# A causal convolution of width 31: three channel tiles moved whole to TensorE, as matmuls with matrices built earlier

## The chip, the cores and the metric

The program runs on one core of a Trainium2 chip. The metric is the device time of one execution in microseconds (us), lower is better. The engines work side by side, each through its own instructions in order, and wait on each other by semaphores: TensorE (PE in the profile; its weight loads are PEld), VectorE (DVE), ScalarE (ACT), GpSimd (POOL) and SyncE (SP, which here only issues transfers).

## The reference

The input x has 256 time steps of 1024 channels, all in float32. Two layers follow each other:

```
layer 0: h = x + even_mixer(rmsnorm(x))          # short convolution and a gated recurrence, w_in, w_out
         h = h + (silu(n @ w1) * (n @ w3)) @ w2  # the gated block, n = rmsnorm(h)
layer 1: u = glu(rmsnorm(h) @ w_pw1 + b_pw1)     # 256 x 1024
         u = causal_depthwise_conv(u, w_dw) + b_dw        # 31 taps per channel
         u = silu(layernorm(u)) @ w_pw2 + b_pw2
         h = h + u
         h = h + moe_swiglu(rmsnorm(h))          # 2 of 8 experts per token
out = rmsnorm(h)
```

The change is in the middle of layer 1. For channel c and time t the convolution is b_dw[c] + the sum over tap = 0..30 of w_dw[tap, c] * u[t + tap - 30, c], with zeros ahead of the first step.

## The kernel before

**Weights.** All weights come in units of 1 MB, 128 partitions of 2048 values: 14 of w_in, 4 of w_out, 22 of w1 and w3, 11 of w2, 8 of pw1 (units 51 to 58), 4 of pw2 (units 59 to 62), then 42 for each expert. SP loads them in this order into a ring of six buffers, `raw` (line 340); it asks for unit k once unit k - 6 is split. For each unit ACT writes the rounded part `w_hi` (`split_hi`, line 316) and VectorE the rest `w_lo` (`split_lo`, line 323), into rings of three. TensorE multiplies with each pair of parts, three matmuls per product. ACT and VectorE call the split of unit k + 2 `tick(k)`, and what stands between two ticks in an engine's program is executed between them: this order, written out by hand, is the schedule.

**Layout.** Behind pw1 the channels lie in eight tiles c = 0..7 of 128 partitions, the 256 time steps along the row. `glu[:, c, :]` holds u with 30 zeros ahead of it (`PAD`).

**pw1 and the gate.** The loop runs over j = 0..3, two units each (lines 382 on TensorE, 664 on ACT, 998 on VectorE). In step j TensorE makes the values and the gates of tiles 2j and 2j + 1 in two banks of PSUM, ACT the sigmoids, and VectorE multiplies them into `glu` (line 1006), which raises `glu_done`.

**The convolution** is shared out by tile and tap, by `OWN_TAPS` (line 36):
- Tiles 0, 2, 4 and 6 belong to VectorE: one instruction per tap, multiplying a shifted row of `glu` by the tap's weight and adding to a sum in PSUM (`conv_taps`, line 985). `DVE_ORDER` (line 50) staggers the tiles, since each tap waits for the last tap of its tile.
- Tiles 1, 3, 5 and 7 belong to ACT and POOL: ACT multiplies (`make_products`, line 648) into a ring of eight products, POOL adds them up (line 520), staggered by `MADE_ORDER`.
- Tiles 4 to 7 keep only 29, 8, 20 and 1 of their taps there. The other 66 taps are done by TensorE: ACT scales the identity by the tap's weight into one of eight `diag` buffers (line 681), and TensorE multiplies it with the shifted `glu` (line 1392), adding up in PSUM.

The products and taps are spread between the ticks of pw1; the rest follows pw1, the diagonals alternating with the last products on ACT.

**After it** ACT copies VectorE's sums to `dwc` (line 691), VectorE adds the parts of the shared tiles (line 1021), TensorE transposes all tiles to time by channel (line 1402), VectorE takes the statistics of the layer norm (line 1026) and POOL the root; VectorE normalizes, TensorE transposes back (line 1409), ACT applies SiLU and VectorE and ACT split. pw2 follows (line 1413). The nine matmuls of `spin(9, 0)` (line 1405) compute nothing that is used; they keep TensorE at work over the statistics.

**POOL** does the roots of the norms (`norm`, line 456), loads their weight rows and does part of the recurrence's decays. Between its norms ahead of the gated block and behind it, it has nothing to do.

Of the kernel before, what the change touches and what calls it, by code (L numbers as in the profile page):

```python
# [7 lines left out]
P = 128  # L8
# [10 lines left out]
T = 256  # L19
# [16 lines left out]
OWN_TAPS = [CONF_K] * 4 + [29, 8, 20, 1]  # L36
SHARED = [c for c in range(KD) if OWN_TAPS[c] < CONF_K]
PE_TAPS = [(c, tap) for c in SHARED for tap in range(OWN_TAPS[c], CONF_K)]
DIAGS = 8


def tap_order(odd, start):


    tiles = range(odd, KD, 2)
    steps = [(start[i] + tap, c, tap) for i, c in enumerate(tiles) for tap in range(OWN_TAPS[c])]
# [10 lines left out]
RAW = 6  # L57
# [8 lines left out]
DENSE = U_PW2 + N_PW2  # L66
CHUNKS = FE // 512
# [33 lines left out]
def build_program(nc, x, ev_norm_mix, ev_w_in, ev_conv_w, hgrn_lower_bounds, ev_gnorm, ev_w_out,  # L101
# [3 lines left out]
    with ExitStack() as ctx:  # L105
# [56 lines left out]
        diag = sb("diag", [P, DIAGS, P])  # L162
# [18 lines left out]
        glu = work[:, 0:KD * (T + PAD)].rearrange("p (c t) -> p c t", c=KD)  # L181
        dwc = work[:, 2304:4352].rearrange("p (c t) -> p c t", c=KD)
# [21 lines left out]
        diag_ready = sem("diag_ready")  # L204
        diag_used = sem("diag_used")
# [101 lines left out]
        pw1, pw2 = od_w_pw1[0], od_w_pw2[0]  # L307

# [46 lines left out]
        def conv_sum(c):  # L355

            return ps[:, (0, 1, 2, 5)[c // 2], 0:T]

        def shared_sum(c):

            return ps[:, (3, 7)[(c - SHARED[0]) // 2], T * (c % 2):T * (c % 2 + 1)]

        def step_of(order, c):

            return order.index((c, OWN_TAPS[c] - 1)) + 1

        def taps_until(c):

            return PE_TAPS.index((c, CONF_K - 1)) + 1
# [5 lines left out]
        def _(sp):  # L375
# [3 lines left out]
            for k in range(N_IN):  # L379
# [11 lines left out]
                if k == 2:  # L391
                    sp.dma_start(mask_rows, const_masks).then_inc(masks_in, 16)
                    sp.dma_start(gnorm_row[:, :], ev_gnorm[0:1, :].to_broadcast([P, P])).then_inc(gnorm_in, 16)
                    sp.dma_start(router[:, :, :], od_router[0].rearrange("(k p) e -> p k e", p=P)).then_inc(router_in, 16)
            for j in range(N_OUT):
# [56 lines left out]
        def _(pool):  # L452
# [14 lines left out]
            pool.memset(mhalf[:, :], -0.5).then_inc(zeroed, 1)  # L467
            pool.wait_ge(zeroed, 1)
# [42 lines left out]
            load_row(od_norm_mix[0:1, :])  # L511
            norm(2)
# [1074 lines left out]
```

## Time and profile before

| | us |
|---|---|
| median of 3 runs | 1473.82 (1473.3 to 1475.4) |
| the profiled execution | 1474.48 |
| its span in the trace | 1472.7 |

| engine | busy us | share |
|---|---|---|
| PE | 1435.4 | 97% |
| PEld | 1231.6 | 84% |
| DVE | 1184.8 | 80% |
| ACT | 961.4 | 65% |
| POOL | 102.0 | 7% |

A row of the trace names the engine, the line of the kernel, the operation and the tiles it writes and reads; "x6" is how many instructions were merged into the row. A plain fp32 matmul appears as two records. The idle time ahead of an instruction stands in brackets with what ended it. Times count from the start of the span, so they are compared with the span, not with the median.

### The profile page before, as it was taken

The page shows a single profiled execution, that of the slowest core. Times are in us where ns is not written, and L with a number is a line of the kernel's source. Part 1 is how long each engine was busy: PE and PEld are TensorE (multiplying, and loading weights), DVE is VectorE, ACT ScalarE, POOL GpSimd, SP SyncE. Part 2 cuts the span into 40 slices and gives each one's busy share as a digit, 9 for nine tenths or more (in the row PEclk, how much of TensorE's full clock was granted, in tenths as well). Part 3 has the DMA queues.
Part 4 walks back from the last instruction along what each step waited for, and adds up shares of the span by engine and source line. Part 5 has one row for each costly group of instructions (what it writes and reads, how often), then busy time and mean ns, then how long its engine had stood idle before and what let it go on. Part 6 is the DMA issues. An engine that isn't in the chain of part 4 may idle for free.

```text
span 1472.7 us, 18631 instructions
## 1 busy us (share of the span) xinstructions
PE 1435.4 (97%) x7580; PEld 1231.6 (84%) x7581; DVE 1184.8 (80%) x946; ACT 961.4 (65%) x799; POOL 102.0 (7%) x125
## 2 busy tenths in 40 slices
PE   7999999999899899999999999999999999999997
PEld 6998999989777788888888888888888888888885
DVE  4776655546975898899899899889989989988996
ACT  5544443435785677777777777777777767777774
POOL 0320000002960000000000000000000000000000
PEclk9999999999999999999999999999999999999999
DMA  9644565554403599999999999999999999999993
GB/s 289 217 138 158 158 190 182 197 184 148 156 17 128 200 359 361 383 362 374 336 352 357 381 376 351 362 350 362 359 383 364 353 360 362 349 366 386 360 361 140
DMA packets 203017, 425.91 MB, mean 289 GB/s; under 512 B 7682, under 2 KB 52866, under 8 KB 202930
## 3 DMA queue, kind: packets, MB, share of 16 engines
q1 hardware_dynamic: 202066, 421.56, 80.5%
q0 software_dynamic: 864, 3.15, 0.6%
q8 instruction: 60, 0.98, 0.3%
q14 instruction: 27, 0.22, 0.0%
HBM read 423.63 MB, written 1.05 MB: 288 GB/s over the span
## 4 chain that ended last, share of the span: by engine, by line
PE 90%; ACT 3%; DVE 2%; POOL 2%; issue 1%; DMA 1%; SPq 0%; POOLq 0%; DVEq 0%; ACTq 0%
PE ps L1218 28%; PE ps L1220 28%; PE ps L1219 28%; PE ps L1523 2%; POOL work L520 2%; ACT diag L681 1%; DMA raw<-in_ev_w_in 1%; PE ps L1292 1%; PE ps L1276 1%; PE ps L1452 1%; ACT xs L660 1%; PE ps L1453 1%; PE ps L1466 0%; PE ps L1467 0%; DVE w_lo L326 0%
## 5 line engine op out<-in xcount | busy, mean ns | idle before, releaser
L326 DVE TENSOR_TENSOR w_lo<-raw,w_hi 128x2048 fp32r<-128x2048 f32 x399 | 914.4, 2294 | 180.5 <-ACT w_hi L321 178.6
L321 ACT ACTIVATE w_hi<-raw 128x2048 fp32r<-128x2048 f32 x399 | 763.9, 1916 | 250.2 <-PE ps L1220 237.8
L1218 PE MATMUL ps<-w_hi,xT_hi 128*128 128x512 f32 (+1 forms) x960 | 373.6, 389 | 1.4 <-DVE xT_lo L1102 1.4
L1220 PE MATMUL ps<-w_hi,xT_lo 128*128 128x512 f32 (+1 forms) x960 | 367.8, 383 | 0.0
L1219 PE MATMUL ps<-w_lo,xT_hi 128*128 128x512 f32 (+1 forms) x960 | 367.1, 382 | 0.0
L1218 PE MATMUL ps<-w_hi,act_hi 128*128 128x512 f32 x600 | 235.4, 392 | 3.0 <-DVE act_lo L1038 1.8
L1219 PE MATMUL ps<-w_lo,act_hi 128*128 128x512 f32 x600 | 234.2, 390 | 0.0
L1220 PE MATMUL ps<-w_hi,act_lo 128*128 128x512 f32 x600 | 234.2, 390 | 0.0
L1218 PEld LDWEIGHTS ps<-w_hi,xT_hi 128*128 128x128 f32 x960 | 180.5, 188 | 36.9 <-DVE w_lo L326 2.3
L1220 PEld LDWEIGHTS ps<-w_hi,xT_lo 128*128 128x128 f32 x960 | 180.4, 188 | 36.1
L1219 PEld LDWEIGHTS ps<-w_lo,xT_hi 128*128 128x128 f32 x960 | 180.7, 188 | 33.4
L1218 PE MATMUL ps<-xT_hi,w_hi 128*128 128x256 f32 x640 | 183.6, 287 | 5.1 <-DVE w_lo L326 2.4
L1219 PE MATMUL ps<-xT_lo,w_hi 128*128 128x256 f32 x640 | 182.4, 285 | 0.0
L1220 PE MATMUL ps<-xT_hi,w_lo 128*128 128x256 f32 x640 | 182.4, 285 | 0.0
L1218 PEld LDWEIGHTS ps<-w_hi,act_hi 128*128 128x128 f32 x600 | 113.1, 188 | 26.4 <-DVE act_lo L1038 2.1
L1220 PEld LDWEIGHTS ps<-w_hi,act_lo 128*128 128x128 f32 x600 | 113.0, 188 | 23.8
L1219 PEld LDWEIGHTS ps<-w_lo,act_hi 128*128 128x128 f32 x600 | 113.1, 189 | 22.7
L1218 PEld LDWEIGHTS ps<-xT_hi,w_hi 128*128 128x128 f32 x640 | 124.3, 194 | 6.3 <-DVE w_lo L326 2.3
L1219 PEld LDWEIGHTS ps<-xT_lo,w_hi 128*128 128x128 f32 x640 | 124.2, 194 | 0.0
L1220 PEld LDWEIGHTS ps<-xT_hi,w_lo 128*128 128x128 f32 x640 | 124.2, 194 | 0.0
L462 POOL TENSOR_SCALAR ms<-ss 128x1 f32<-128x1 f32 x10 | 2.3, 231 | 1228.4 <-ACT xs L548 1228.4
L520 POOL TENSOR_TENSOR work<-work,xs 128x256 f32<-128x256 f32 x67 | 60.2, 913 | 26.2 <-ACT xs L660 23.6
(209 smaller groups left out, 909.2 us busy)
## 6 DMA issues: line engine op xcount, KB each, us to landing
raw<-in_od_moe_w SPq DMA_DIRECT2D x336, 1024.0 KB, 7.1
raw<-in_ev_ffn_w SPq DMA_DIRECT2D x33, 1024.0 KB, 5.3
raw<-in_ev_w_in SPq DMA_DIRECT2D x14, 1024.0 KB, 9.7
raw<-in_od_w_pw SPq DMA_DIRECT2D x12, 1024.0 KB, 5.2
raw<-in_ev_w_out SPq DMA_DIRECT2D x4, 1024.0 KB, 4.8
h<-in_x SPq DMA_DIRECT2D x2, 512.0 KB, 3.9
out<-xs SPq DMA_DIRECT2D x4, 256.0 KB, 2.2
row<-in_ev_norm_mix POOLq DMA_DIRECT2D x1, 512.0 KB, 6.7
```

Of the source, the lines that this page charges most:

```text
L321: act.activation(hi_unit(k), raw[:, k % RAW, :], ACT.Copy).then_inc(hi_done, 1)
L326: dve.tensor_tensor(lo_unit(k), raw[:, k % RAW, :], hi_unit(k).bitcast(F32), ALU.subtract).then_inc(lo_done, 1)
L520: pool.tensor_tensor(dwc[:, c, :], dwc[:, c, :], prod[:, step % PRODUCTS, :], ALU.add).then_inc(pool_step, 1)
L660: ins = act.activation(prod[:, step % PRODUCTS, :], glu[:, c, tap:tap + T], ACT.Copy, scale=wt)
L681: act.activation(diag[:, n % DIAGS, :], ident, ACT.Copy, scale=vecT[:, c, V_DW + tap:V_DW + tap + 1]).then_inc(diag_ready, 1)
L1218: pe.matmul(into, a_hi, b_hi, start=start, stop=False)
L1219: pe.matmul(into, a_hi, b_lo, start=False, stop=False)
L1220: return pe.matmul(into, a_lo, b_hi, start=False, stop=stop)
L1276: pe.matmul(ps[:, bank, 0:256], ident, cst[:, 0:256], start=True, stop=True)
L1292: ins = pe.matmul(ps[:, 4 + t, P * hd:P * (hd + 1)], a[:, at], b[:, at], start=True, stop=True)
L1452: pe.matmul(to, xs_hi[:, t, ch], which, start=t == 0, stop=False)
L1523: ins = pe.transpose(ps[:, 4, P * b:P * (b + 1)], moe_p[(c - 1) % 2][:, P * b:P * (b + 1)], ident)
```

## The change

Tiles 0, 2 and 4 stay with VectorE and tiles 1 and 3 with ACT and POOL, now with all 31 taps. Tiles 5, 6 and 7 go to TensorE with all their taps. Each is cut into two halves q of 64 channels, and TensorE's 128 rows hold 64 channels at the odd-phase and the even-phase time steps. `feed[:, q, :]` holds a half tile so arranged. One matmul then treats two taps at once, for two output phases: a half tile is the sum of 16 matmuls (`SHIFTS`) with 128 x 128 matrices, of which each has up to four diagonals of 64 taps' weights. The result `halves` has the channels at odd and even time steps in the two halves of the partitions. The other tiles' transposes and the layer norm's output follow that order of time (even and odd steps apart), and ACT's SiLU puts it back.

The matrices of one half tile, 16 x 128 x 128, are 1 MB, the size of a unit. They are made from the taps early on: at the start four DMAs bring the taps into rows (33 rows: taps shifted by one for the second phase, and the bias), TensorE transposes them behind unit 2, and VectorE copies them out behind the split of unit 5. Under the gated block POOL multiplies them into pieces of 128 x 512, in two buffers, and stores them to DRAM. Behind the units of pw1, SP loads these six matrices into the ring in place of units 59 to 64, which are those that come next and now wait for the half tile that frees the buffer.

In the last step of pw1, unit 60 is split later than before, behind the gates on VectorE and behind four products on ACT.

```diff
-OWN_TAPS = [CONF_K] * 4 + [29, 8, 20, 1]
+DVE_TILES, MADE_TILES, PE_TILES = [0, 2, 4], [1, 3], [5, 6, 7]
+HALVES = 2 * len(PE_TILES)
+SHIFTS = (CONF_K + 1) // 2
-DVE_ORDER = tap_order(0, [0, 18, 33, 44])
-MADE_ORDER = tap_order(1, [0, 15, 29, 30])
+DVE_ORDER = tap_order(DVE_TILES, [0, 18, 33])
+MADE_ORDER = tap_order(MADE_TILES, [0, 15])
...
         def split_hi(act, k, turn=0):
-            act.wait_ge(landed[k % RAW], 16 * turn + 16 * (k // RAW + 1))
+            act.wait_ge(landed[k % RAW], 16 * turn + 16 * (k // RAW + (2 if k >= U_PW2 else 1)))
...
         def load(sp, k, src, turn=0):
-            if k >= RAW:
+            if isinstance(turn, int) and U_PW2 <= RAW * turn + k < U_PW2 + RAW:
+                sp.wait_ge(half_done, RAW * turn + k - U_PW2 + 1)
+            elif k >= RAW:
                 sp.wait_ge(lo_done, RAW * turn + k - RAW + 1)
```

SP, behind the load of unit 2 and behind those of pw1:

```diff
+                    for odd in range(2):
+                        sp.dma_start(spread[1 - odd:CONF_K + 1 - odd, :, odd, :],
+                                     od_w_dw[0][:, first:].rearrange("r (q c) -> r q c", q=HALVES)).then_inc(taps_in, 16)
+                        sp.dma_start(spread[CONF_K + 1:TAP_ROWS, :, odd, :],
+                                     od_b_dw[0:1, first:].rearrange("r (q c) -> r q c", q=HALVES)).then_inc(taps_in, 16)
...
+            for q in range(HALVES):
+                k = U_PW2 + q
+                sp.wait_ge(lo_done, k - RAW + 1)
+                for b in range(2):
+                    sp.wait_ge(mats_out[b], 16 * 2 * (q + 1))
+                sp.dma_start(raw[:, k % RAW, :], mats[q]).then_inc(landed[k % RAW], 16)
```

POOL, between the norms ahead of the gated block and behind it:

```diff
+            for n in range(4 * HALVES):
+                q, i = n // 4, n % 4
+                if n >= 2:
+                    pool.wait_ge(mats_out[n % 2], 16 * (n // 2))
+                pool.tensor_tensor(mat_ring[:, n % 2, :].rearrange("p (i c) -> p i c", i=8),
+                                   pair_ident[:, :].unsqueeze(1).to_broadcast([P, 8, P // 2]),
+                                   pair_taps[:, q, 8 * i:8 * (i + 1)].unsqueeze(2).to_broadcast([P, 8, P // 2]),
+                                   ALU.mult).then_inc(mats_made, 1)
+                pool.wait_ge(mats_made, n + 1)
+                pool.dma_start(mats[q][:, 512 * i:512 * (i + 1)], mat_ring[:, n % 2, :]).then_inc(mats_out[n % 2], 16)
```

ACT, the steps of pw1 and what follows:

```diff
             for j in range(N_PW1 // 2):
+                last = j == N_PW1 // 2 - 1
                 tick(U_PW1 + 2 * j)
                 if j:
-                    make_products(7)
-                tick(U_PW1 + 2 * j + 1)
+                    make_products(5 if last else 7)
+                if not last:
+                    tick(U_PW1 + 2 * j + 1)
...
-            for n, (c, tap) in enumerate(PE_TAPS):
...
+            make_products(4)
+            tick(U_PW2 - 1)
+            make_products(4)
+            copy_sum(0)
+            make_products(4)
+            copy_halves(5)
             make_products(len(MADE_ORDER) - made[0])
+            copy_sum(2)
+            copy_halves(6)
+            copy_halves(7)
+            copy_sum(4)
```

VectorE, the gate of tiles 5, 6 and 7, and the end of the last step:

```diff
+                    for half in range(2):
+                        at = slice(64 * half, 64 * (half + 1))
+                        for odd in range(2):
+                            every = slice(T * m + odd, T * (m + 1), 2)
+                            ins = dve.scalar_tensor_tensor(feed[64 * odd:64 * (odd + 1), 2 * (c - PE_TILES[0]) + half, PAD // 2:],
+                                                           ps[at, bank, every], vecT[at, c, V_BA:V_BA + 1],
+                                                           sg[j % 2][at, every], ALU.add, ALU.mult)
...
+            conv_taps(18 * j, 9)
+            tick(U_PW2 - 1)
             conv_taps(18 * j + 9)
-            for c in SHARED:
```

TensorE, behind pw1 (the left-out lines are the transposes of tiles 0 to 3, the 12 of half tiles with 64 rows each, and those of tile 4):

```diff
+            for q in range(HALVES):
+                k = U_PW2 + q
+                if q % 2 == 0:
+                    pe.wait_ge(glu_done, PE_TILES[q // 2] + 1)
+                pe.wait_ge(landed[k % RAW], 16 * (k // RAW + 1))
+                for n in range(SHIFTS):
+                    ins = pe.matmul(half_sum(q), raw[:, k % RAW, P * n:P * (n + 1)], feed[:, q, n:n + P],
+                                    start=n == 0, stop=n == SHIFTS - 1)
+                ins.then_inc(half_done, 1)
...
+            pe.wait_ge(pool_step, len(POOL_ORDER))
+            pe.wait_ge(half_copied, 2)
+            pe.wait_ge(conv_copied, 2)
...
+            pe.wait_ge(half_copied, 3)
...
+            pe.wait_ge(conv_copied, 3)
...
             spin(9, 0)
```

## Rows read from the trace of the kernel before

**Rows 1.** The page: the span in 40 slices, busy tenths of the DMA engines.

```profile
DMA  9644565554403599999999999999999999999993
```

**Rows 2.** Windows: us, busy us and (instructions) of PE, PEld, DVE, ACT, POOL; PEclk; DMA.

```profile
347.00:394.40 47.40, 46.78 (x384) 46.20 (x384) 41.72 (x62) 33.54 (x55) 30.26 (x30) 1.00 0.48 167
394.40:400.70 6.30, 0.00 (x0) 0.00 (x0) 5.60 (x11) 4.45 (x8) 6.30 (x8) 0.71 0.49 166
400.70:432.30 31.60, 31.56 (x132) 25.02 (x132) 24.83 (x60) 31.34 (x97) 23.29 (x31) 0.95 0.11 34
```

**Rows 3.** Timeline of TensorE around the convolution: start us, us, engine, line, operation.

```profile
394.07 0.28 PE L1220 MATMUL ps<-xT_hi,w_lo 128*128 128x256 f32 x1
400.73 31.56 PE L1392 MATMUL ps<-work,diag 128*128 128x256 f32 x132 [6.38 <-ACT diag L681]
432.66 1.10 PE L1402 MATMUL ps<-cst,work 128*128 128x128 f32 x8 [0.36 <-POOL work L520]
...
435.03 4.05 PE L1276 MATMUL ps<-cst 128*128 128x256 f32 x18
439.28 1.09 PE L1409 MATMUL ps<-cst,xs 128*128 128x128 f32 x8 [0.20 <-DVE xs L1033]
```

**Rows 4.** Timeline of VectorE: taps, gates, waits and statistics.

```profile
368.00 4.68 DVE L994 SCALAR_TENSOR_TENSOR ps<-work,vecT,ps 128x256 f32<-128x256 f32 x9
...
401.99 0.87 DVE L1006 SCALAR_TENSOR_TENSOR work<-ps,vecT,work 128x256 f32<-128x256 f32 x2
...
409.62 16.02 DVE L994 SCALAR_TENSOR_TENSOR ps<-work,vecT,ps 128x256 f32<-128x256 f32 x40
432.64 1.41 DVE L1021 TENSOR_TENSOR work<-work,ps 128x256 f32<-128x256 f32 x4 [7.00 <-ACT work L691]
433.97 2.48 DVE L1026 BATCH_NORM_STATS2 lnst<-ps 128x6 f32<-128x512 f32 x4
```

**Rows 5.** Windows, a stretch of the gated block.

```profile
180.00:240.00 60.00, 60.00 (x502) 60.00 (x501) 31.84 (x21) 24.50 (x21) 0.00 (x0) 1.00 0.56 179
```

**Rows 6.** Timeline of POOL: a norm, and adds in pw1.

```profile
340.46 0.18 POOL L462 TENSOR_SCALAR ms<-ss 128x1 f32<-128x1 f32 x1 [187.50 <-ACT xs L548]
...
388.83 4.24 POOL L520 TENSOR_TENSOR work<-work,xs 128x256 f32<-128x256 f32 x6
```

**Rows 7.** Groups by line and form: busy us and mean ns of one, idle before.

```profile
L500 POOL TENSOR_TENSOR xs<-cross_off,work 128x512 f32<-128x512 f32 x1 | 1.0, 1049 | 6.0 <-PE ps L1292 6.0
```

**Rows 8.** DMA issues from 320 to 470 us: count, KB each, median us to landing.

```profile
raw<-in_od_moe_w SPq DMA_DIRECT2D x7, 1024.0 KB, 5.0
row<-in_od_b_pw POOLq DMA_DIRECT2D x1, 512.0 KB, 3.7
```

**Rows 9.** Timeline at the start: TensorE's transposes, VectorE's split of unit 3.

```profile
22.56 0.69 PE L1321 MATMUL ps<-cst,work 42*128 42x42 f32 x8
...
34.54 2.29 DVE L326 TENSOR_TENSOR w_lo<-raw,w_hi 128x2048 fp32r<-128x2048 f32 x1
```

**Rows 10.** Timeline of ACT in pw1's last step: split of unit 59, products.

```profile
390.79 1.90 ACT L321 ACTIVATE w_hi<-raw 128x2048 fp32r<-128x2048 f32 x1
392.59 1.69 ACT L660 ACTIVATE xs<-work,vecT 128x256 f32<-128x256 f32 x4
```

**Rows 11.** Timeline of TensorE: eight fp32 matmuls of 128 columns.

```profile
57.22 1.95 PE L1292 MATMUL ps<-xs 128*128 128x128 f32 x16
```

**Rows 12.** The chain that ended last, 360 to 400: start us, us, what.

```profile
371.81 0.75 POOL work L520
...
372.69 2.78 POOL work L520
```

**Rows 13.** Line 864: durations in ns, smallest, median, largest, over eight levels.

```profile
L864 DVE TENSOR_TENSOR xs<-xs,ps x8: 673/681/682, 54.2 to 108.4; 128x512 f32<-128x512 f32 x8
```

**Rows 14.** Windows of 1 us in TensorE's idle stretch and behind it.

```profile
396.40:397.40 1.00, 0.00 (x0) 0.00 (x0) 1.00 (x4) 0.65 (x3) 1.00 (x3) 0.81 0.66 145
...
403.70:404.70 1.00, 1.00 (x5) 0.82 (x5) 1.00 (x4) 0.80 (x3) 1.00 (x3) 0.92 0.88 272
```

More of the change, by code:

```diff
@@ L32, with tap_order @@
 PAD = CONF_K - 1
-OWN_TAPS = [CONF_K] * 4 + [29, 8, 20, 1]
[L37 to L46, printed above, removed]
+DVE_TILES, MADE_TILES, PE_TILES = [0, 2, 4], [1, 3], [5, 6, 7]
+SLICED = 5
+HALVES = 2 * len(PE_TILES)
+SHIFTS = (CONF_K + 1) // 2
+FEED = (T + PAD) // 2
+TAP_ROWS = CONF_K + 2
+def tap_order(tiles, start):
+    steps = [(start[i] + tap, c, tap) for i, c in enumerate(tiles) for tap in range(CONF_K)]
     return [(c, tap) for _, c, tap in sorted(steps)]
-DVE_ORDER = tap_order(0, [0, 18, 33, 44])
-MADE_ORDER = tap_order(1, [0, 15, 29, 30])
+DVE_ORDER = tap_order(DVE_TILES, [0, 18, 33])
+MADE_ORDER = tap_order(MADE_TILES, [0, 15])
 POOL_ORDER = [(c, tap) for c, tap in MADE_ORDER if tap]
@@ L66 @@
 DENSE = U_PW2 + N_PW2
+assert HALVES == RAW and P * SHIFTS == UNIT
 CHUNKS = FE // 512
@@ L203, in build_program @@
         tile_done = sem("tile_done")
-        diag_ready = sem("diag_ready")
-        diag_used = sem("diag_used")
+        rows_zeroed = sem("rows_zeroed")
+        taps_in = sem("taps_in")
+        taps_turned = sem("taps_turned")
+        taps_ready = sem("taps_ready")
+        ident_paired = sem("ident_paired")
+        mats_made = sem("mats_made")
+        mats_out = [sem(f"mats_out{b}") for b in range(2)]
+        half_done = sem("half_done")
+        half_copied = sem("half_copied")
         pool_step = sem("pool_step")
@@ L981, in _ @@
             dve.memset(glu[:, :, 0:PAD], 0.0)
+            dve.memset(feed[:, :, 0:PAD // 2], 0.0)
             turned_lo(2, 0)
@@ L1386, in _ @@
                 by_channel(U_PW1 + 2 * j + 1, 5 + 2 * (j % 2))
-            for n, (c, tap) in enumerate(PE_TAPS):
-                first = tap == OWN_TAPS[c]
-                if first:
-                    pe.wait_ge(glu_done, c + 1)
-                pe.wait_ge(diag_ready, n + 1)
-                pe.matmul(shared_sum(c), diag[:, n % DIAGS, :], glu[:, c, tap:tap + T],
-                          start=first, stop=tap == CONF_K - 1).then_inc(diag_used, 1)
-            for half in range(2):
-                if half == 0:
-                    pe.wait_ge(pool_step, step_of(POOL_ORDER, 3))
-                    pe.wait_ge(conv_copied, 2)
-                else:
-                    pe.wait_ge(conv_step, len(DVE_ORDER) + len(SHARED))
-                for t in range(TT):
-                    for c in range(4):
-                        ins = pe.transpose(ps[:, 4 + 2 * t + half, P * c:P * (c + 1)],
-                                           dwc[:, 4 * half + c, P * t:P * (t + 1)], ident)
-                    ins.then_inc(conv_turned, 1)
+            for q in range(HALVES):
+                k = U_PW2 + q
[6 more added lines that the diff above has]
+                ins.then_inc(half_done, 1)
@@ L1405, in _ @@
+            pe.wait_ge(conv_copied, 3)
+            for t in range(TT):
+                turn_tile(4, t).then_inc(conv_turned, 1)
             spin(9, 0)
```

114 lines of the change are left out of this document (72 added, 42 removed).

## The prediction

> **What bounds the kernel now.** I read the page first. Nearly the whole span is TensorE working through weights, and the slices show one place where transfers all but stop (the 0) [rows 1]. The stage table shows why [rows 2]: the pointwise projection pw1 keeps TensorE busy to 394.4 us; then TensorE does nothing for 6.3 us; then comes the convolution, 400.7 to 432.3, with ACT busy all of it. TensorE's timeline dates the edges: the last matmul of pw1 starts at 394.07, the first diagonal one at 400.73 [rows 3]. In the convolution ACT is the bound, with diagonals and products in turn: VectorE has finished its taps at 425.6 (409.62 + 16.02) and stands 7.0 us until ACT's copies [rows 4]. The stage ends with four stats instructions, at 433.97 + 2.48 = 436.45 us [rows 4]. Behind it stand normalization, transposes, SiLU, split and pw2, which stay. So the question is what happens to 436.45, and whether anything earlier moves.
>
> **Parts with little effect.** Under the gated block POOL makes 24 pieces of 128x512, each multiplied and stored. TensorE works in every us of that block [rows 5], so this costs nothing while POOL is done before its next normalization at 340.46 us; ahead of that it stands idle for 187.5 [rows 6]. That leaves 7.8 us a round. The nearest row with a broadcast operand of this size takes 1.05 us [rows 7], and a transfer of POOL's queue, twice the size, landed in 3.7 [rows 8]; a round is under 6 even if the two buffers don't overlap. Taken as 0; without the cover, 24 us for each us by which a round passes 7.8.
>
> At the start, six transposes of 33 rows stand on TensorE behind unit 2. Eight like them took 0.69 [rows 9], so 0.5 us, which I count in full. The four small DMAs ahead of load 3 push that load back, and with it VectorE's split of unit 3, which ends at 34.54 + 2.29 = 36.8 [rows 9]. The copy of the taps stands on VectorE behind a split that is two units ahead. I take +0.5; bounds 0 and +2.
>
> The matrices take the buffers in which units 59 to 64 lay (four of pw2, two of the experts). The last is asked for when unit 58 is split, and then pw1 still has a unit to go; 5 us suffice for a landing [rows 8]. That costs nothing, but it moves those six loads: each now waits for a half tile on TensorE.
>
> **The wait that this adds.** In pw1's last step ACT and VectorE still split unit 59, as now (ACT at 390.79) [rows 10]. But unit 59 is now loaded only after the first half tile is multiplied, and TensorE gets to that only after all of pw1. Both engines run in order, so behind this split stand, on ACT, the products that feed POOL and the sigmoids of tiles 6 and 7; on VectorE, 48 taps and the gates of tiles 6 and 7; and behind those gates four of the six half tiles. In numbers:
> - pw1 ends at 394.35 (394.07 + 0.28). The first half tile is 16 fp32 matmuls of 128 columns; 8 such, as 16 records, took 1.95 us [rows 11], 0.112 a record, so 32 records are 3.6: 397.95.
> - One megabyte landed in 5.0 us with little ahead of it [rows 8]: 403.0. (By the Trainium skill, "SBUF — State Buffer", section "The DMA setup-cost knee", a transfer takes about 2 us plus its bytes at 436 GB/s, an estimated 4.4 us here, and the sum would be 0.6 less. The trace disagrees with that.)
> - ACT splits in 1.90 [rows 10]: 404.9. So ACT and VectorE stand some 12 us.
>
> **POOL after the wait.** There are 60 adds (67 before). By 391 ACT has made 35 products, two of them first taps that need no add. So 33 adds can run, and POOL stops near 395. From 405.4 come 27 more. Adds whose tiles take turns go at 0.70 (6 in 4.24) [rows 6]; adds of one tile alone, each waiting for the last, start 0.88 apart (371.81, 372.69) [rows 12]. The order leaves 12 of the first kind and, with two tiles 15 apart, 15 of the second: 8.4 + 13.2 = 21.6. An add that meets a VectorE split took 2.78 instead of 0.75 [rows 12]; two splits come, 2.0 each, less a little: 405.4 + 21.6 + 3.9 = 430.9. ACT keeps ahead of this: 4 products took 1.69 [rows 10].
>
> **VectorE after the wait.** Interleaved taps cost 0.40 (16.02 / 40); taps of one tile alone 0.52 (4.68 / 9) [rows 4]. Three tiles are now staggered instead of four, so the last 15 taps belong to tile 4 alone. From 404.9: split 2.4 to 407.3 (2.29 unhindered [rows 9]); 9 taps 3.7; the gates of tiles 6 and 7 as eight pieces of 64x128; 9 taps 3.6; the second split 2.4; 15 taps 6.0; 15 lone taps 7.8. A gate piece isn't in the trace. Two whole gates took 0.87 [rows 4], 0.43 each; half the elements give from 0.21 to the whole 0.43, and I take 0.27, as part of it is fixed. With 2.2 for the eight the taps end at 433.0 and tile 4's copy at 433.5. Bounds of the eight, 1.7 and 3.5: -0.5 and +1.3. So VectorE, not POOL, ends the stage.
>
> The pieces read PSUM at every second element. The trace has such a read: of VectorE's eight multiplies with PSUM the first level takes every second element and the others blocks, and all last 673 to 682 ns [rows 13]. The Trainium skill, "SBUF — State Buffer", section "Door 1: The DMA port swizzle", gives PSUM lines of two fp32 values and says that non-contiguous access slows matmuls significantly. If this held for VectorE, the eight would cost an estimated 1.1 us more and the sum would be +1.6 instead of +0.5; the trace speaks against it.
>
> **The tail.** TensorE finishes half tile 1 at 401.6, idles to the gate at 412, ends the other four near 428.2 (64 x 0.224 = 14.3, and 1.6 for a low clock), and idles again to 430.9. The clock rows show what an idle does: after pw1 the granted clock fell from 1.0 by 397.4, and the half clock (1.2 of 2.4 GHz) stayed over the idle and the first diagonals until about 404 [rows 14]. Before, diagonals ran up to the transposes; now they may run at half clock. At full, 8 transposes take 1.10 [rows 3], the 12 half ones 1.0 (0.086 each, as rows 9): both are done by 433.0, while VectorE is at its taps; tile 4's two follow its copy. The stats then run on VectorE from 433.0 to 435.6: -0.9. At half clock the transposes end near 435.3, the stats near 436.6; and the fill of nine matmuls behind them, which takes 4.05 us [rows 3] and was done 0.2 before the next transposes (439.28), runs over by 1 to 1.5. That makes +0.9; with the whole fill at half clock, +2.8. I take the middle of -0.9 and +0.9: 0.
>
> **Sum.** Start +0.5, stage 0: +0.5. What is removed (66 diagonals on ACT, 18 taps and four adds on VectorE, 7 adds on POOL) is about what the 12 us of standing cost. The profiled execution took 1474.48 (span 1472.7), 0.66 over the median of the runs, 1473.82; with +0.5 it would be 1475.0, and the median 1474.3. About 0.2% (2.95 us) is what a measurement can tell from no change: the forecast is no change.
>
> **Rivals.**
> - *TensorE's clock is low in the tail.* Slower: the transposes and the whole fill run at 1.2 GHz, the last transposes come 2.8 us late, and pw2, which begins with some 3 us of low clock even now, keeps it longer: +0.5 + 2.8 + 0.5, 1477.6. It decides from a fill that ends after 438.5. For: two idles and only short work between 428 and 434. Against: the fill itself is work without a gap.
> - *VectorE's order is longer.* It ends the stage, so all of it counts. At 0.43 for each piece and another us in handovers behind the late unit: +0.5 + 1.3 + 1.0, 1476.6. For: load, two splits, gates and taps stand in one row. Against: each term but the gates is a row.
> - *The late unit doesn't hold.* Were ACT and VectorE not standing, VectorE would end near 421 and POOL near 421 too, and the stage some 11 us earlier: 1463, faster. For: ACT has lost 66 diagonals. Against: unit 59 cannot lie in its buffer before the matrix there is used.
> - *The matrices come late.* If a round on POOL takes 9 us, normalization waits 29 us: 1503. It decides from 7.8. Against: rows 7 and 8.
>
> **Chances.** Forecast 0.52 (0.48 within 0.2%, 0.02 above, 0.02 below), low clock 0.15 (0.10 slower, 0.05 within), VectorE's order 0.13 (0.05 slower, 0.08 within), late unit not holding 0.09, late matrices 0.05, anything else 0.06 (half faster, half slower). Faster 0.14, same 0.61, slower 0.25. The range goes from 1471.0, stage and gates at their low ends with 1.5 us for what I don't see, to 1478.5, the clock rival with a later start; it leaves out the third and fourth.
>
> **What would show it.** ACT's split of unit 59 ending near 405 and a hole of some 10 us in POOL's adds; POOL's last add near 431, VectorE's last tap near 433; stats ending between 435.5 and 437. If the adds run without a hole, or the stats end before 434 or after 438.5, a step is wrong; also if TensorE waits anywhere in the gated block, or pw1 doesn't end about 0.5 us later than now.

## The result and the profile after

The changed kernel takes 1481.35 us (median of 5 runs, 1480.27 to 1483.04) against 1473.82 (5 runs, 1473.3 to 1476.01): 1.0048 times as long, 95% interval 1.0033 to 1.0063. It is slower by 7.5 us, more than the 0.2% that can be told from no change, and outside the range 1471.0 to 1478.5. The forecast was no change at 1474.3.

The profiled execution took 1481.35 us, its span 1479.5 (1472.7 before). The page's DMA slices have lost the hole that [rows 1] show:

```profile
span 1479.5 us, 18735 instructions
...
DMA  7835686564353599999999999999999999999993
```

The places at which the two traces stand apart, from their timelines (times in us from the start of each span):

| | before | after | grown by |
|---|---|---|---|
| fill matmuls ahead of pw1 start | 340.34 | 345.16 | 4.8 |
| pw1 ends | 394.35 | 400.01 | 0.8 |
| last statistics end | 436.45 | 441.37 | -0.7 |
| pw2's first matmul | 443.47 | 449.13 | 0.7 |
| pw2 done (first square of the next norm) | 465.86 | 471.48 | 0 |
| last of the four copies behind the gather | 488.27 | 495.22 | 1.3 |
| first output DMA issued | 1467.57 | 1474.57 | 0 |

So the convolution, which the change is about, ends as the forecast had it, 0.7 sooner counted from pw1's end. Most of the loss lies 300 us ahead of it.

**The start.** SyncE's timeline (start us, us, engine, line, operation, count) shows its four new DMAs ahead of load 3, which is the first of the eleven in the last line:

```profile
18.35 0.44 SPq L411 DMA_DIRECT2D router<-in_od_router  x1
18.83 2.87 SPq L416 DMA_DIRECT2D mat_ring<-in_od_w_dw  x1
21.73 4.13 SPq L418 DMA_DIRECT2D mat_ring<-in_od_b_dw  x1
25.91 0.41 SPq L416 DMA_DIRECT2D mat_ring<-in_od_w_dw  x1
26.36 2.29 SPq L418 DMA_DIRECT2D mat_ring<-in_od_b_dw  x1
28.71 36.32 SPq L361 DMA_DIRECT2D raw<-in_ev_w_in  x11
```

They stand in the queue for 9.8 us (18.83 to 28.65). In the kernel before, load 3 was issued at 18.96:

```profile
6.57 7.44 SPq L344 DMA_DIRECT2D raw<-in_ev_w_in  x2
14.05 3.91 SPq L392 DMA_DIRECT2D work<-in_const_masks  x1
...
18.96 39.77 SPq L344 DMA_DIRECT2D raw<-in_ev_w_in  x11
```

The size doesn't explain the times: the second DMA brings 6 pieces and took 4.13, the third brings 186 and took 0.41. What follows, on ScalarE, VectorE and TensorE ("idle before <- releaser" in brackets):

```profile
33.94 1.92 ACT L336 ACTIVATE w_hi<-raw 128x2048 fp32r<-128x2048 f32 x1 [6.66 <-DMA raw<-in_ev_w_in]
...
39.89 2.29 DVE L341 TENSOR_TENSOR w_lo<-raw,w_hi 128x2048 fp32r<-128x2048 f32 x1
...
42.24 0.58 PE L1291 MATMUL ps<-xT_hi,w_hi 128*128 128x256 f32 x1 [4.98 <-DVE w_lo L341]
```

ScalarE's split of unit 3 waits 6.7 us for the load (it began at 28.59 before, 33.94 now, so 5.35 of the 9.75 us by which the load is asked for later arrive there); VectorE's split of [rows 9] slips from 34.54 to 39.89, and TensorE stands 5.0 us for it, where before it was busy without a gap from 26 to 49 us. What the DMA engines did meanwhile (windows: us, busy us and (instructions) of PE, PEld, DVE, ACT and POOL, granted clock, DMA share, GB/s):

```profile
22.00:26.00 4.00, 3.14 (x29) 2.89 (x28) 3.31 (x3) 3.15 (x3) 0.00 (x0) 1.00 0.09 25
26.00:29.00 3.00, 3.00 (x27) 3.00 (x27) 2.84 (x6) 1.27 (x2) 0.00 (x0) 1.00 0.08 18
...
39.00:44.00 5.00, 1.76 (x8) 1.76 (x9) 4.78 (x9) 3.86 (x4) 0.00 (x0) 0.63 1.10 348
```

Between 22 and 29 us they are nearly idle, at 0.08 to 0.09 of 16 engines, that is 1.3 to 1.4 of them. So SyncE wasn't held up because the engines together had too much to move. The last line is TensorE's hole and the low clock behind it (0.63).

**The wait in the convolution** came as predicted. ACT, VectorE and POOL behind pw1's end at 400.01:

```profile
408.47 1.91 ACT L336 ACTIVATE w_hi<-raw 128x2048 fp32r<-128x2048 f32 x1 [13.34 <-DMA raw<-in_od_w_pw]
...
410.41 2.29 DVE L341 TENSOR_TENSOR w_lo<-raw,w_hi 128x2048 fp32r<-128x2048 f32 x1 [10.93 <-ACT w_hi L336]
...
416.33 2.92 DVE L1070 SCALAR_TENSOR_TENSOR work<-ps,vecT,work 64x128 f32<-64x128 f32 x8
...
425.14 13.84 DVE L1057 SCALAR_TENSOR_TENSOR ps<-work,vecT,ps 128x256 f32<-128x256 f32 x30
438.89 2.48 DVE L1099 BATCH_NORM_STATS2 lnst<-ps 128x6 f32<-128x512 f32 x4
...
385.50 14.59 POOL L565 TENSOR_TENSOR work<-work,xs 128x256 f32<-128x256 f32 x15
410.85 10.84 POOL L565 TENSOR_TENSOR work<-work,xs 128x256 f32<-128x256 f32 x13 [10.77 <-ACT xs L705]
422.14 14.11 POOL L565 TENSOR_TENSOR work<-work,xs 128x256 f32<-128x256 f32 x14 [0.45 <-POOL work L565]
```

VectorE and POOL stand some 10.8 us, from 400 to 411, ACT 13.3. The split of unit 59 ends at 410.38, 10.37 behind pw1's end (10.55 predicted). VectorE's last tap ends at 438.98 and the statistics of [rows 4] at 441.37.

**The tail.** TensorE's fill and the next transposes, which answer to the last rows of [rows 3]:

```profile
439.91 5.61 PE L1349 MATMUL ps<-cst 128*128 128x256 f32 x18
445.36 1.91 PE L1501 MATMUL ps<-cst,xs 128*128 128x128 f32 x16
```

The fill takes 5.61 us instead of 4.05, at a granted clock of 0.72 from 440 to 445.5, and pushes the transposes back: the overrun named in the tail's step. At the gather the clock is low again:

```profile
489.70:495.70 6.00, 5.48 (x29) 5.27 (x28) 2.08 (x3) 2.27 (x4) 0.00 (x0) 0.62 0.00 0
```

### The profile page after: what moved, and what is told of

It reads as the page before. It is cut to its first block, busy times and chain, and to the rows that moved or that the text cites. A ratio compares the mean times of both kernels' runs of the same rounds, so it can differ in the third digit from the quotient of the medians.

```text
span 1479.5 us, 18735 instructions
## 1 busy us (share of the span) xinstructions
PE 1431.4 (97%) x7652; PEld 1233.6 (83%) x7653; DVE 1188.9 (80%) x935; ACT 939.8 (64%) x729; POOL 144.4 (10%) x168
## 4 chain that ended last, share of the span: by engine, by line
PE 90%; DVE 5%; SPq 2%; ACT 1%; issue 1%; DMA 1%; POOL 0%; POOLq 0%; DVEq 0%; ACTq 0%
PE ps L1291 28%; PE ps L1293 28%; PE ps L1292 28%; DVE ps L1057 2%; PE ps L1614 2%; DVE w_lo L341 1%; PE ps L1349 1%; PE ps L1365 1%; PE ps L1543 1%; PE ps L1544 1%; SPq L361 1%; PE ps L1557 0%; PE ps L1558 0%; SPq L418 0%; ACT w_hi L336 0%
## 5 line engine op out<-in xcount | busy, mean ns | idle before, releaser
L809 ACT ACTIVATE work<-ps 128x512 f32<-128x512 f32 x56 | 33.5, 599 | 40.6 <-PE ps L1293 40.6
```

The source lines that it names most:

```text
L809: act.activation(moe_s[c % 2], ps[:, 2 * (c % 2), :], ACT.Silu).then_inc(silu_done, 1)
```

## The experiments

| kernel | us (median) | over before (95%) |
|---|---|---|
| late_taps | 1473.18 | 1.000 (0.999 to 1.001) |
| before_taps | 1479.75 | 1.0046 (1.0029 to 1.0063) |
| before_rows32 | 1474.12 | 1.0006 (0.9995 to 1.0017) |
| before_rows | 1473.28 | 0.9997 (0.9984 to 1.001) |
| after_rows16 | 1474.34 | 1.0013 (1.0003 to 1.0024) |
| late_split | 1474.56 | 1.0008 (0.9998 to 1.0018) |
| late_both | 1465.81 | 0.9949 (0.9932 to 0.9965) |
| best | 1464.87 | 0.995 (0.993 to 0.997) |
| best_fill | 1464.2 | 0.9944 (0.9926 to 0.9962) |
| best_tail5 | 1462.95 | 0.993 (0.9917 to 0.9942) |

The kernel before took 1473.51, 1474.03 and 1472.99 beside the three groups of runs (late_taps, before_taps, late_split and late_both; before_rows32, before_rows, best and best_fill; the others). after_contig and after_noprod ran once each, for their rows.

### Is it the start? late_taps and before_taps

Take the four DMAs away from the start of the changed kernel. On SyncE one line is added, and the wait and the DMAs behind it stay as they are; TensorE's transposes and VectorE's copy (to k == 11) move along:

```diff
+                if k == 8:
                     sp.wait_ge(rows_zeroed, 1)
                     first = PE_TILES[0] * P
...
-                if k == 2:
+                if k == 10:
                     pe.wait_ge(taps_in, 16 * 4)
```

> The changed kernel with SyncE's four DMAs of the taps moved from behind load 2 to behind load 8, TensorE's six transposes from behind unit 2 to behind unit 10, and VectorE's copy to just before the eighth decay. Theory A (SyncE's issue: the four DMAs stand 9.8 us on a queue that is still full of the start's transfers, so load 3 is issued late, which cost 4.8 us): load 3 is issued near 19 us as before, the first fill ahead of pw1 starts near 340.5 instead of 345.2, and the time falls by 4.8 to about 1476.5; each of the four issues, now on a queue with few transfers in it, takes under 1 us. Rival B (small pieces cost this wherever they stand): the four issues take 10 us again and the gain is under 2 us, 1479.5 or more. Rival C (the start's loss is given back later, by a higher clock or less queueing): 1481, no gain.

1473.18 us: 8.2 less than the changed kernel, where theory A had 4.8, and level with the kernel before. Rival C falls. Load 3 is issued at 18.9 and the first fill starts at 339.05. But the four issues are no shorter in their new place, against theory A's "under 1 us each":

```profile
34.51 2.97 SPq L417 DMA_DIRECT2D mat_ring<-in_od_w_dw  x1
37.52 6.41 SPq L419 DMA_DIRECT2D mat_ring<-in_od_b_dw  x1
43.98 0.41 SPq L417 DMA_DIRECT2D mat_ring<-in_od_w_dw  x1
44.43 2.08 SPq L419 DMA_DIRECT2D mat_ring<-in_od_b_dw  x1
```

They stand 11.9 us there too; rival B's condition is met, and only its price isn't, as nothing waits for the loads behind: TensorE works without a gap from 34 to 49 us. While the last of them stand, from 44.0 to 46.5 us, the DMA share is 0.08 at 19 GB/s, as in the changed kernel.

Now the four DMAs alone in the kernel before:

```diff
+                    for odd in range(2):
+                        sp.dma_start(spread[1 - odd:CONF_K + 1 - odd, :, odd, :],
+                                     od_w_dw[0][:, 640:].rearrange("r (q c) -> r q c", q=6)).then_inc(taps_in, 16)
+                        sp.dma_start(spread[CONF_K + 1:CONF_K + 2, :, odd, :],
+                                     od_b_dw[0:1, 640:].rearrange("r (q c) -> r q c", q=6)).then_inc(taps_in, 16)
```

> The kernel before with only the four taps DMAs of the change behind load 2, into the first 33 rows of the buffer for the diagonal matrices (nothing reads them; ScalarE waits for them just ahead of the first diagonal matrix, 370 us later). Theory A (the issue alone makes the loss of the start): load 3 is issued near 28.7 instead of 19.0, and the time rises by 4.8 to about 1478.6. Rival B (the loss of the start is TensorE's wait for the taps and the six transposes, or VectorE's copy): 1474, no change, since neither is in this kernel.

1479.75, 6.2 over the kernel before (interval 4.3 to 9.3); load 3 is issued at 28.82 and the first fill starts at 345.35. The DMAs alone make the loss, without matrices, transposes or half tiles. That they do is shown by both runs; why they do is not, and "a queue that is still full" has fallen with the windows above.

### Why do four small DMAs stand 10 us? before_rows32, before_rows, after_rows16

Both new kernels are before_taps with other DMAs. The first brings 32 rows instead of 31:

```diff
-                        sp.dma_start(spread[1 - odd:CONF_K + 1 - odd, :, odd, :],
-                                     od_w_dw[0][:, 640:].rearrange("r (q c) -> r q c", q=6)).then_inc(taps_in, 16)
+                        sp.dma_start(spread[1 - odd:CONF_K + 2 - odd, :, odd, :],
+                                     pw1[0:CONF_K + 1, 640:1024].rearrange("r (q c) -> r q c", q=6)).then_inc(taps_in, 16)
```

> The kernel before with the four DMAs of the run before_taps, except that the two large ones bring 32 rows of six 256-byte pieces (from pw1's matrix) instead of 31 rows of the taps; the two bias DMAs of one row and six pieces stay. Nothing reads what they bring. Between 22 and 29 us of the changed kernel the DMA engines moved 25 GB/s at a share of 0.09, 1.4 of the 16 engines, so the queue was not full of transfers. Theory B (31 rows can't be shared out over 16 engines evenly and go through one of them, 384 pieces one after another in 5.4 us, and SyncE's next issue stands until that one engine has room): 32 rows are shared out, the two large issues take under 1 us each, and most of the loss goes: 1474 to 1476. Rival C (each further DMA in flight takes a place, whatever its form): 1479.5 as in before_taps. Rival D (pieces of 256 bytes are slow on any number of engines): 1479 too, with the DMA share far above 0.09 while they move.

1474.12: the loss is gone with one row more. SyncE's timeline:

```profile
18.92 2.82 SPq L399 DMA_DIRECT2D diag<-in_od_w_pw  x1
21.78 0.83 SPq L401 DMA_DIRECT2D diag<-in_od_b_dw  x1
22.66 0.68 SPq L399 DMA_DIRECT2D diag<-in_od_w_pw  x1
23.38 0.68 SPq L401 DMA_DIRECT2D diag<-in_od_b_dw  x1
24.11 34.64 SPq L345 DMA_DIRECT2D raw<-in_ev_w_in  x11
```

The first issue is as long as ever (2.82, against "under 1 us each"), the other three take 0.7 to 0.8 instead of 4.13, 0.41 and 2.29, and load 3 is issued 4.6 us sooner than in before_taps. The windows show the engines back at work by 26 us:

```profile
22.00:26.00 4.00, 2.38 (x20) 2.12 (x20) 3.23 (x3) 3.07 (x3) 0.00 (x0) 0.92 0.29 71
26.00:29.00 3.00, 3.00 (x17) 3.00 (x16) 2.90 (x7) 1.42 (x2) 0.00 (x0) 0.54 1.08 368
```

The second brings four whole rows:

```diff
+                    for r in range(4):
+                        sp.dma_start(flat[r:r + 1, :], od_b_dw[0:1, :]).then_inc(taps_in, 16)
```

> The kernel before with four DMAs at the same place that each bring one whole 4 KB row of the bias, into four rows of the buffer for the diagonal matrices: the same number of DMAs, one row each, no small pieces. Theory B (many pieces on one engine): four rows are few pieces, so the loss is at most what four issues take, 1474 to 1475.5. Rival C (each further DMA takes a place): 1479.5.

1473.28, no loss: rival C falls, the number of DMAs is not it. Rival D falls with before_rows32, whose pieces have the same 256 bytes. Since before_rows32 also reads another tensor (pw1's matrix), the next run matters: it keeps the taps as its source. Last, theory B in the changed kernel, where only a part of the pieces can be shared out:

```diff
-                        sp.dma_start(spread[1 - odd:CONF_K + 1 - odd, :, odd, :],
-                                     od_w_dw[0][:, first:].rearrange("r (q c) -> r q c", q=HALVES)).then_inc(taps_in, 16)
+                        for r, n in ((0, 16), (16, CONF_K - 16)):
+                            sp.dma_start(spread[1 - odd + r:1 - odd + r + n, :, odd, :],
+                                         od_w_dw[0][r:r + n, first:].rearrange("r (q c) -> r q c", q=HALVES)).then_inc(taps_in, 16)
```

> The changed kernel with each of its two taps DMAs of 31 rows cut in two, 16 rows and 15 rows, at the same place behind load 2: six DMAs instead of four, the same pieces. Theory B (32 rows were shared out over the DMA engines and cost nothing in before_rows32, 31 rows went through one): the 16 rows are shared out, the 15 are not; the pieces that go one after another fall from 384 to 192, 2.7 us instead of 5.4, load 3 is issued near 25 instead of 28.7, and most of the start's loss goes: 1474.5 to 1476.5. Rival C (each further DMA takes a place): two more DMAs make it worse, 1482 or more. Rival E (any DMA into few rows is slow, whatever their number): no change, 1481.

1474.34, 7.0 under the changed kernel, with two DMAs more than it has:

```profile
18.79 3.30 SPq L417 DMA_DIRECT2D mat_ring<-in_od_w_dw  x2
22.13 0.83 SPq L419 DMA_DIRECT2D mat_ring<-in_od_b_dw  x1
23.01 1.52 SPq L417 DMA_DIRECT2D mat_ring<-in_od_w_dw  x2
24.57 0.68 SPq L419 DMA_DIRECT2D mat_ring<-in_od_b_dw  x1
25.29 33.74 SPq L361 DMA_DIRECT2D raw<-in_ev_w_in  x11
```

Load 3 is issued at 25.29 as theory B had it. It reaches ScalarE 1.85 us later than before (30.44 against 28.59), and the first fill starts no later for that (339.54): so much lateness is free. 5.35 us of it, in the changed kernel, are not.

But theory B had a detail wrong: the two DMAs of 15 rows were to go through one engine. The two issues with them take 3.30 and 1.52 us for two DMAs each, not long for that, and two further DMAs are enough to account for 25.29 against before_rows32's 24.11. The rule that fits these runs is in the Trainium skill, "DMA: Bandwidth & Descriptors", section "Why a DMA increments its semaphore by 16 and not by 1": in my words, a DMA runs on k engines, the largest number up to 16 that divides the size of the slowest dimension above one on both its sides. That makes 16 engines for 32 or 16 rows, 15 for 15, and one for 31, a prime. The traces agree as far as they go: with 31 rows a share of 0.08 to 0.09 (one engine of 16 would be 0.06) and some 70 of the 256-byte pieces in a us; with 32 rows a share of 0.29 from 22 to 26 us, though load 3, issued at 24.11, has a part in that. They name no engine for a transfer, so the one engine itself is seen only through these numbers; and what exactly an issue waits for (4.13 us with 6 pieces, 0.41 with 186) is left open.

### What is the wait for unit 59 worth? late_split, late_both, best

In late_split the split of unit 59, tick(U_PW2 - 2), moves behind the gates; first ScalarE, then VectorE. late_both adds the edit of late_taps.

```diff
-                tick(U_PW1 + 2 * j)
+                if not last:
+                    tick(U_PW1 + 2 * j)
...
             make_products(4)
+            tick(U_PW2 - 2)
+            make_products(4)
             tick(U_PW2 - 1)
-            make_products(4)
             copy_sum(0)
...
-                tick(U_PW1 + 2 * j)
+                if not last:
+                    tick(U_PW1 + 2 * j)
...
-            conv_taps(18 * j, 9)
+            conv_taps(18 * j, 15)
+            tick(U_PW2 - 2)
+            conv_taps(18 * j + 15, 9)
             tick(U_PW2 - 1)
-            conv_taps(18 * j + 9)
+            conv_taps(18 * j + 24)
```

> The changed kernel with the split of unit 59 taken out of the last pw1 step: ScalarE makes the last two sigmoids and four products ahead of it, VectorE the last gates and fifteen taps. The taps DMAs stay at the start. Theory A (the wait of ScalarE for unit 59, 10.4 us behind pw1's end, holds the sigmoids, the products and with them VectorE and GpSimd; in the changed kernel all three are idle for 10.8 us): GpSimd's last addition ends near 426 instead of 436.3, VectorE's taps near 428 instead of 439, and the time falls by about 11 to 1470. Rival B (the hold is covered, TensorE's half tiles or the late load are the bound): TensorE's six half tiles need 22.5 us behind pw1's end, so the stage can't end before about 423 by them alone; if loads 59 to 62 come late instead, pw2 waits for them and under 4 us are gained: 1477 or more.

> Both edits of the two runs beside it together: taps DMAs behind load 8, split of unit 59 behind the last gates. If the two costs are separate the gains add up: 4.8 and 11, about 1465.5, 0.6% under the kernel before. If the hold only moves (VectorE's taps and splits are the stage's bound once it is gone), 1469 or more.

late_split takes 1474.56, 6.8 less than the changed kernel (11 expected; POOL's last addition ends at 432.2 where 426 was expected); late_both 1465.81, as expected, under the kernel before with its whole interval. The wait is a cost of its own: the sum of the gains of late_taps and late_split (15.0) is that of late_both (15.5). What was left of the wait is seen on late_both's POOL and TensorE:

```profile
403.41 4.84 POOL L566 TENSOR_TENSOR work<-work,xs 128x256 f32<-128x256 f32 x4 [4.44 <-ACT xs L706]
408.70 13.95 POOL L566 TENSOR_TENSOR work<-work,xs 128x256 f32<-128x256 f32 x14 [0.45 <-ACT xs L706]
...
422.71 1.99 PE L1484 MATMUL ps<-cst,work 128*128 128x128 f32 x8 [8.57 <-POOL work L566]
...
426.23 4.41 PE L1355 MATMUL ps<-cst 128*128 128x256 f32 x18
```

ScalarE still stands for unit 59 ahead of the products, so POOL stands 4.4 us, and TensorE stands 8.6 for POOL and runs the transposes in 1.99 us instead of 1.23 at a lower clock. The run best makes twelve products ahead of that split:

```diff
-            make_products(4)
+            make_products(12)
             tick(U_PW2 - 2)
             make_products(4)
             tick(U_PW2 - 1)
             copy_sum(0)
-            make_products(4)
             copy_halves(5)
```

> late_both with twelve of ScalarE's products instead of four ahead of the split of unit 59, and no four between the split of unit 60 and the copy of the halves. In late_both GpSimd ran out of products for 4.4 us behind that split and ended at 422.7, after VectorE's taps at 421.1; TensorE stood 8.6 us for it. Theory (GpSimd's wait is what is left of the hold): it ends near 418, VectorE's taps at 421 become the last, the stage ends 2.5 earlier, 1463.3. Rival (VectorE's additions and GpSimd's share a port, so GpSimd's time doesn't shrink): 1465.5 as late_both.

1464.87, 0.9 less than late_both where 2.5 were expected; the intervals overlap. The stage itself gained what was expected, but not the time:

```profile
402.61 15.78 POOL L566 TENSOR_TENSOR work<-work,xs 128x256 f32<-128x256 f32 x14 [0.45 <-POOL work L566]
...
421.99 2.48 DVE L1104 BATCH_NORM_STATS2 lnst<-ps 128x6 f32<-128x512 f32 x4
...
423.05 5.74 PE L1354 MATMUL ps<-cst 128*128 128x256 f32 x18
428.63 1.91 PE L1506 MATMUL ps<-cst,xs 128*128 128x128 f32 x16
```

POOL ends at 418.4 without a hole, and the statistics are done at 424.47, 3.1 before late_both's; then the fill runs 5.74 us and the transposes start at 428.63, only 1.9 sooner. pw2 starts 2.2 us sooner (432.40 against 434.60), but between 430.5 and 440 us its granted clock is 0.82, where late_both has 1.00 at the same place (432.5 to 442), and the gather starts only 0.6 sooner (471.94 against 472.52). So most of the gain went to matmuls at a lower clock.

### The clock behind the stage: best_fill, best_tail5

best_fill adds the first hunk to best, best_tail5 both:

```diff
+            pe.wait_ge(conv_copied, 1)
+            spin(8, 0)
             pe.wait_ge(pool_step, len(POOL_ORDER))
...
-            spin(9, 0)
+            spin(5, 0)
```

> The run best, with eight fill matmuls on TensorE (3.6 us at the full clock) between the half tiles and the wait for GpSimd's last addition. In late_both the transposes behind that wait took 1.99 us against 1.23 in late_taps, and the fill and the transposes of the normed rows ran partly at the lower level of the clock. Theory (the idle stretch lowers the clock): about 1 us less than best, 1462.3. Rival (the clock falls anyway, or the fill overruns GpSimd's end): no less than best.

> The run best_fill with five instead of nine fill matmuls between the last transposes of the convolution and those of the normed rows. In best_fill this fill ran 5.74 us instead of 4.05, partly at the lower level of the clock, and ended 1.1 us behind the normed rows of the first tile (ready at 428.1). Theory (the overrun is on the path): 1.1 us less, 1463.1. Rival (with a shorter fill the clock is at its lower level for longer in pw2 or the gather): 1464 or more.

best_fill took 1464.2 against best's 1464.87, best_tail5 1462.95: less by 0.7 and by 1.25 where 1 and 1.1 were expected, but each with an interval that overlaps the one above, so neither step is settled. best, best_fill and best_tail5 lie under the kernel before with their whole intervals. In best_fill's trace the idle stretch is filled, the transposes take 1.23, and the second fill still takes 5.74. In best_tail5 it is done ahead of the normed rows, but runs at the low clock all the same:

```profile
424.09 3.77 PE L1354 MATMUL ps<-cst 128*128 128x256 f32 x10
428.50 1.09 PE L1508 MATMUL ps<-cst,xs 128*128 128x128 f32 x8 [0.64 <-DVE xs L1111]
```

```profile
424.00:428.00 4.00, 3.86 (x12) 2.59 (x11) 2.85 (x6) 0.99 (x1) 1.84 (x3) 0.60 0.37 136
```

Five matmuls, ten records, took 3.77 us there, at a granted clock of 0.60. Whether the fill ahead of POOL's end helps stays open; the idle stretch alone doesn't explain the low clock.

### Two sizes: after_contig, after_noprod

```diff
-                            every = slice(T * m + odd, T * (m + 1), 2)
+                            every = slice(T * m + P * odd, T * m + P * (odd + 1))
```

> The changed kernel with VectorE's pieces of the gates reading 128 consecutive elements of PSUM and of the sigmoid instead of every other one; the values of tiles 5 to 7 are so not the reference's. A piece takes 0.365 us in the changed kernel where 0.27 was predicted (eight pieces 2.92 instead of 2.2). Theory (the stride in the PSUM read costs it): the pieces take 0.27 to 0.30, eight of them 2.2 to 2.4. Rival (each piece of 64 rows has this price, by its start and its end): 0.36, no change.

```profile
L1070 DVE SCALAR_TENSOR_TENSOR work<-ps,vecT,work x12: 332/350/358, 393.6 to 418.2; 64x128 f32<-64x128 f32 x12
```

0.332 to 0.358 us a piece, median 0.350, to the ns what they are with the stride in the changed kernel: the stride costs nothing, a piece of 64 rows has this price.

```diff
-                    make_products(5 if last else 7)
+                    pass
...
-                if not last:
-                    make_products(7)
```

> The changed kernel with ScalarE's products for tiles 1 and 3 all made behind pw1, so that GpSimd adds nothing during pw1 and all its 60 additions come behind it (the end of the stage is later by some 33 us for it, and that is not what is looked at). VectorE's splits of units 56 to 58 took 2.66 to 2.81 us in the changed kernel's pw1, and TensorE waited 1.4 us for them where it waited 0.6 before. Theory (GpSimd's additions beside them slow the splits): they take 2.27 to 2.31, and TensorE's wait for them in pw1 is under 0.7. Rival (VectorE's own order makes them late): they stay at 2.66 to 2.8 or TensorE's wait stays at 1.4.

Durations in ns of VectorE's splits in pw1 (smallest, median, largest), and TensorE's first product of each triple in pw1 with its idle time at the end, here and in the changed kernel:

```profile
L341 DVE TENSOR_TENSOR w_lo<-raw,w_hi x7: 2281/2286/2293, 352.6 to 388.5; 128x2048 fp32r<-128x2048 f32 x7
```

```profile
L1289 PE MATMUL ps<-xT_hi,w_hi 128*128 128x256 f32 x128 | 36.3, 284 | 0.8 <-DVE xT_lo L874 0.8
```

```profile
L1291 PE MATMUL ps<-xT_hi,w_hi 128*128 128x256 f32 x128 | 36.5, 285 | 2.3 <-DVE w_lo L341 1.4 <-DVE xT_lo L876 0.8
```

The splits take 2.28 to 2.29 us, and TensorE's wait for them (1.4 us in the changed kernel, 0.6 before) is gone. This run takes away ScalarE's products and GpSimd's additions together, but the timelines tell the two apart. A split is slow when it starts while an addition is under way:

| kernel | split starts | takes | the addition under way ends |
|---|---|---|---|
| changed | 384.90 | 2.81 | 385.56 |
| changed | 391.16 | 2.78 | 391.79 |
| before | 385.77 | 2.51 | 386.12 |
| before | 379.73 | 2.31 | 379.89 |
| before | 372.58 | 2.28 | none (the last ended at 372.55) |
| changed | 410.41 | 2.29 | none |

The more is left of the addition, the longer the split takes; so it is in all six of the last splits of both kernels. Beside the one at 410.41 ScalarE makes five products, and it isn't slowed. The kernel before has fewer slow ones because its splits start nearer to an addition's end. The next addition, in turn, lasts until the split is over: the one at 385.50 takes 2.81 us instead of 0.75.

## Why the prediction was wrong

**The step that failed: the start.** "The four small DMAs ahead of load 3 push that load back ... I take +0.5; bounds 0 and +2." The term measured +4.8 in the trace, 6.2 in before_taps and 8.2 as what late_taps gave back (the last two are timed, and hold what the clock does with the shift). The path was named rightly: load 3, VectorE's split of unit 3, then TensorE. The size was not. The 0.5 is the six transposes (they took 0.55); the push on load 3 got nothing in the sum, and its upper bound of 2 rests on no row. What it ran into is the issue of these DMAs on SyncE, 9.8 us, long because of the 31 rows: with 32, or 16 and 15, most of it is gone. The trace before had a sign of it in SyncE's timeline, where the issue of loads 1 and 2 took 7.44 us and that of the masks 3.91: an issue isn't a fixed 0.4 us. No row of SyncE stood under this step, and the number of rows, which decides, was not weighed.

**pw1 itself: +0.8, put at nothing.** The prediction had pw1's end 0.5 later, for the start alone; it came 5.66 later. Three splits start amid additions of GpSimd more than before, and TensorE waits 0.8 more: a collision which the prediction counted behind pw1 (its "2.78 instead of 0.75") and not in it.

**The gated block: 0,** as predicted. POOL's rounds end near 238 us; it is then idle for 107 us.

**The wait and its length: as predicted.** The split ends 10.37 us behind pw1's end for 10.55. Load 59 is issued at 403.62, 3.61 behind pw1's end (3.6 predicted), and ScalarE starts 4.85 later (5.0 of [rows 8]). The prediction's 0.112 a record is not 1.95 / 16, which is 0.122; as a distance from start to start it held. POOL's adds take 25.4 us from the first to the end of the last (25.5 predicted).

**VectorE behind it: near.** The eight pieces took 2.92 us instead of 2.2 (bounds 1.7 and 3.5), and the taps end 38.97 behind pw1's end for 38.65. The rule of the Trainium skill that was weighed there ("SBUF — State Buffer", section "Door 1: The DMA port swizzle") speaks of matmuls that read PSUM non-contiguously; carried over to VectorE it gave an estimated 1.1 more. 0.7 came, but not from a stride: with it gone the pieces last the same (after_contig).

**The tail: in its bounds, its 0 by luck.** On the clock of the kernel before (5.66 less) POOL's last add ends at 430.6, VectorE's last tap at 433.3 and the statistics at 435.7, for 431, 433 and 435.5 to 437. Counted from pw1's end the statistics end 0.7 sooner, the fill is slow and gives 0.7 back at pw2: together 0, as taken. That is the good branch for the statistics and the bad one for the fill, not the middle of either. The rival of the low clock had the place right: the fill is slow in the changed kernel (5.61) and ends at 439.9 on the clock before, behind its 438.5. Its price of 3.3 didn't come. Nor is it the change that sets the slow fill: after_rows16 and late_taps have the same stage and fill in 4.05, and there pw2 starts 48.5 and 48.3 us behind pw1's end, 0.7 and 0.8 sooner than in the kernel before (49.1).

**The gather: +1.3, not foreseen.** Granted clock 0.62 there. before_rows32 has no part of the changed convolution and takes 4.42 us from the first to the last of those four copies (482.80 to 487.22), as the changed kernel does (4.49), where the kernel before takes 3.31 and after_rows16 2.88. So this comes and goes with small shifts of the whole, and no part of the change is shown to cause it.

**The rivals.** None of the four is what made the loss; of the low clock the condition came, but not the price. The one that the late unit doesn't hold priced the wait at some 11 us; late_both, where it is mostly gone, took 1465.81 for its 1463. With the start's DMAs cut (after_rows16) or moved (late_taps) the kernel takes 1474.34 and 1473.18, where 1474.3 was forecast: the convolution's new form takes about as long as the old one, and nearly all of the 7.5 us goes to four DMAs that bring 96 KB.

## What to carry to other kernels

What a DMA put ahead of a load on the same queue can cost is set by how long its issue stands, less the slack of that load, and not by what it brings: read the durations of issues in the queue's own timeline, and give small transfers a number of rows that can be shared out (16 or 32 here, not 31), or put them where the next load has time. When an order of work is kept and a buffer is given to something else, find out what the next load's new wait holds back on every in-order engine: moving one split behind the gates was worth 7 us. And count a stage's gain at the end of what follows; from late_both to best the stage gained 3.1 us and the time 0.9.

## What the runs showed of the hardware

- 384 pieces of 256 bytes, in two DMAs of 31 rows and two of one, kept the DMA engines at a share of 0.08 to 0.09 and 18 to 25 GB/s (22 to 29 us of the changed kernel) while SyncE's issues stood 9.8 us; with 32 rows instead of 31 the four issues took 5.0 us together and the kernel lost nothing.
- VectorE's 128x2048 split takes 2.28 us, and up to 2.86 (in best, at 405.25) when it starts while a 128x256 addition of GpSimd is under way. The addition that starts beside a split lasts 2.4 to 2.8 us instead of 0.73 to 0.75. GpSimd's last 14 additions take 13.95 us in late_both, where one split falls among them, and 15.78 in best, where two do.
- A gate piece of 64x128 on VectorE takes 0.35 us with and without a stride of two in PSUM, against 0.47 for a whole gate of 128x256 (medians).
